# Latent and attention orders rearranged, and the waiting matmuls on constants removed, in a two-layer decoder on eight cores

### What is the reference?

```python
for i in range(2):                                   # layer 0: latent attention, layer 1: window attention
    sh_m, sc_m, g_m, sh_f, sc_f, g_f = split(silu(c) @ ada_w[i] + ada_b[i])
    h = x * (1 + sc_m) + sh_m
    y = mla_mixer(h) if i == 0 else swa_mixer(h)
    x = layer_norm(ALPHA * x + g_m * y)
    h = x * (1 + sc_f) + sh_f
    y = (silu(h @ w_gate) * (h @ w_up)) @ w_down
    x = layer_norm(ALPHA * x + g_f * y)

# mla_mixer: lat = h @ w_in is cut into q_lat (384), kv_lat (256), k_rope (64)
#   q = rms_norm(q_lat) @ w_q_b       8 heads, 128 plain + 64 rotated columns
#   kv = rms_norm(kv_lat) @ w_kv_b    8 heads, keys 128 + values 128
#   causal softmax over all 1024 keys, then @ w_o
# swa_mixer: 16 query heads, 4 key heads of 64, a window of 128 keys, a learned sink per head
```

### What does the change do?

It does two things. First, the orders of DVE, ACT and POOL in the latents and in attention are changed: the first half of h is split before the second is scaled; `split(3)` moves behind `round_h(1)` on ACT and behind `split_h(1)` on DVE; the work on group 3 (`scale_h(3)`, `round_h(3)`, `split_h(3)`) moves behind the normalisation of the first four latents and behind `qt_lo`; the first six `add_vec` move to later places; `split(7)` goes ahead of both `rotate_q`; nine instead of eleven adds stand before attention, the last of them behind `rotate_q(1)`; in attention the place "probs1" has an add in heads 1 to 7 instead of 0, 1, 3, 5, 7. POOL's first `load_vec` waits for the first half of h instead of for the first fold, and its loads for "probs1" move to the block of t = 0. Second, `keep_clock` and all its calls are removed.

```diff
-EARLY = KC + 3
+EARLY = KC + 1
-    ... ("probs1", (0, 1, 3, 5, 7)), ...
+    ... ("probs1", range(1, 8)), ...
@@ tensor @@
-            def keep_clock(count, bank):
-                for _ in range(count):
-                    pe.matmul(ps[:, bank, 0:2 * P], ident[:], band[:].rearrange("p a n -> p (a n)"), start=True, stop=True,
-                              skip_group_check=True)
-            def h_transposes(t, s, bank, beside=0):
+            def h_transposes(t, s, bank):
                 for i in range(2):
-                    if i:
-                        keep_clock(beside, bank + 1)
                     pe.wait_ge(h_ok[t], 2 * s + i + 1)
...
                     if u == 1 and layer == 0:
-                        keep_clock(22, 7)
                         h_transposes(1, 0, 2)
...
             h_transposes(0, 0, 4)
-            keep_clock(8, 7)
             feed_forward(0)
...
-            keep_clock(9, 7)
-            h_transposes(0, 1, 6, 4)
-            keep_clock(5, 5)
+            h_transposes(0, 1, 6)
...
-            keep_clock(8, 7)
             h_transposes(1, 1, 2)
...
-            keep_clock(4, 2)
             pe.wait_ge(sk_round, 4)
...
             pe.wait_ge(skt_copied, 2)
-            keep_clock(4, 2)
             pe.wait_ge(skl_copied, 2)
...
                     pe.wait_ge(sqt_copied, 4)
-                    keep_clock(14, 7)
                     window_scores(2)
-                    keep_clock(6, 7)
                 pe.wait_ge(sp_ok, j + 1)
...
-            keep_clock(20, 5)
-            h_transposes(0, 2, 4, 8)
+            h_transposes(0, 2, 4)
             feed_forward(1)
@@ scalar @@
             split(2)
+            round_h(1)
             split(3)
-            round_h(1)
...
             rms_root(slice(0, 4), KVRANK, 6)
-            round_h(3)
             for c in range(QC):
                 act.activation(qt_hi[:, c, :], ...)
             round_kr(0)
+            round_h(3)
             kv_squares(4)
@@ vector @@
-            def split_h(g):
-                for i in range(2):
+            def split_h(g, halves=range(2)):
+                for i in halves:
                     dve.tensor_tensor(h_lo[g % 2][:, cs, :], ...).then_inc(h_split, 1)
-                    if g:
-                        add_vec(2 * g + i - 2)
+                    if g > 1:
+                        add_vec(2 * g + i - 4)
...
             split(0)
+            split_h(0, (0,))
             scale_h(0, 1)
-            split_h(0)
+            split_h(0, (1,))
             split(1)
             scale_h(1, 0)
             split(2)
-            split(3)
             scale_h(1, 1)
             split_h(1)
+            split(3)
...
             copy_kv(2)
-            scale_h(3, 0)
-            scale_h(3, 1)
             copy_kv(3)
             norm_kv(0)
-            split_h(3)
             for c in range(QC):
                 dve.scalar_tensor_tensor(qt_lo[:, c, :], ...)
             rest_kr(0)
+            scale_h(3, 0)
+            scale_h(3, 1)
             copy_kv(4)
+            split_h(3)
             copy_kv(5)
             latent_out(0)
-            add_vec(6)
+            add_vec(4)
             split(4)
             copy_kv(6)
-            add_vec(7)
+            add_vec(5)
             copy_kv(7)
             norm_kv(1)
             rest_kr(1)
             split(5)
             split(6)
             latent_out(1)
-            for s in range(KC, EARLY):
+            for s in range(6, EARLY - 1):
                 add_vec(s)
...
+            split(7)
             rotate_q(0)
-            split(7)
             rotate_q(1)
+            add_vec(EARLY - 1)
             rest_q(2)
@@ gpsimd @@
-            pool.wait_ge(fold0_mm, 1)
-            load_vec(0)
+            pool.wait_ge(h_split, 1)
             clear_vec(0)
-            for s in range(1, KC - 1):
+            for s in range(KC - 1):
                 load_vec(s)
...
-                    for place in (("max0",), ("probs1", "max1", "values"))[t]:
+                    for place in (("max0", "probs1"), ("max1", "values"))[t]:
```

More of the change, by code:

```diff
@@ L57 @@
 DVE_VECS = [(1, 1), (1, 0), (1, 2), (1, 4), (1, 3), (1, 5)]
-EARLY = KC + 3
+EARLY = KC + 1
 VEC_AT = {}
 for _h in range(8):
-    for _place, _heads in (("max0", range(8)), ("probs1", (0, 1, 3, 5, 7)), ("max1", (0, 2, 4, 6, 7)), ("values", (2, 4, 6))):
+    for _place, _heads in (("max0", range(8)), ("probs1", range(1, 8)), ("max1", (0, 2, 4, 6, 7)), ("values", (2, 4, 6))):
         if _h in _heads:
```

### Where does the old version spend its time?

One profiled execution on the slowest core, in us unless ns is written; L12 is line 12 of the kernel. 1 busy time (PEld: TensorE's weight loads), 2 busy tenths in 40 slices (PEclk: granted clock), 3 DMA queues, 4 the chain that ended last, 5 costly groups with the idle time before them and its releaser, 6 DMA issues.

```text
span 695.1 us, 8030 instructions; the slowest of 8 cores (678.8 to 695.1 us)
## 1 busy us (share of the span) xinstructions
PE 598.1 (86%) x3018; PEld 496.2 (71%) x3018; DVE 547.3 (79%) x640; ACT 314.9 (45%) x430; POOL 157.9 (23%) x189
## 2 busy tenths in 40 slices
PE   0259586879999999789989999999999889999894
PEld 0259585769888987667768778778777657788683
DVE  4779877577788774986689888888788859799986
ACT  2044351554555442253314344344346756777671
POOL 7910120031222114446111114110000220008300
PEclk9999888998999999999999999999999999999997
DMA  8994736124242218926999997997552853899920
GB/s 253 344 297 123 248 131 220 52 91 152 83 146 76 92 61 261 337 93 227 326 315 297 345 327 289 336 321 276 183 230 86 314 218 122 296 329 341 380 105 30
DMA packets 29706, 152.15 MB, mean 219 GB/s; under 512 B 3890, under 2 KB 3938, under 8 KB 18660
## 3 DMA queue, kind: packets, MB, share of 16 engines
q1 hardware_dynamic: 16420, 105.40, 43.8%
q0 software_dynamic: 13248, 46.24, 19.6%
HBM read 151.10 MB, written 0.52 MB: 218 GB/s over the span
## 4 chain that ended last, share of the span: by engine, by line
PE 55%; DVE 22%; DMA 13%; ACT 4%; issue 4%; POOL 2%; SPq 0%; DVEq 0%; ACTq 0%; POOLq 0%
PE ps L403 16%; PE ps L405 16%; PE ps L404 15%; DVE w_lo L1276 8%; DMA ada_raw<-in_ada_w 7%; DMA ada<-in_ada_w 3%; DMA ln_b<-in_ln 2%; PE ps L585 2%; DVE acc L1315 2%; PE ps L637 1%; DVE xg L1322 1%; DVE ht L1580 1%; DVE ht L1578 1%; DVE acc L1298 1%; ACT w_hi L932 1%
## 5 line engine op out<-in xcount | busy, mean ns | idle before, releaser
L1276 DVE TENSOR_TENSOR w_lo<-w_raw,w_hi 128x2048 fp32r<-128x2048 f32 (+2 forms) x89 | 208.1, 2344 | 40.4 <-ACT w_hi L932 39.6
L932 ACT ACTIVATE w_hi<-w_raw 128x2048 fp32r<-128x2048 f32 (+2 forms) x89 | 165.4, 1872 | 27.6 <-PE ps L405 27.6
L403 PE MATMUL ps<-w_hi,ht_hi 128*128 128x512 f32 x296 | 121.9, 412 | 10.3 <-DVE w_lo L1276 7.3
L405 PE MATMUL ps<-w_hi,ht_lo 128*128 128x512 f32 x296 | 116.4, 393 | 0.0
L404 PE MATMUL ps<-w_lo,ht_hi 128*128 128x512 f32 x296 | 116.2, 393 | 0.0
L403 PEld LDWEIGHTS ps<-w_hi,ht_hi 128*128 128x128 f32 x296 | 55.9, 189 | 27.4 <-DVE w_lo L1276 6.6
L405 PEld LDWEIGHTS ps<-w_hi,ht_lo 128*128 128x128 f32 x296 | 56.0, 189 | 12.2
L404 PEld LDWEIGHTS ps<-w_lo,ht_hi 128*128 128x128 f32 x296 | 56.0, 189 | 11.5 <-issue 1.2
L1884 POOL DMA_DIRECT2D ada_raw<-in_ada_w x48 | 26.0, 542 | 126.4 <-DVE acc L1603 79.1
L403 PE MATMUL ps<-w_hi,ft_hi 128*128 128x512 f32 x132 | 51.8, 392 | 2.1 <-DVE w_lo L1276 1.0
L405 PE MATMUL ps<-w_hi,ft_lo 128*128 128x512 f32 x132 | 51.5, 390 | 0.0
(11 more groups left out here) (277 smaller groups left out, 1337.3 us busy)
## 6 DMA issues: line engine op xcount, KB each, us to landing
w_raw<-in_w_gu SPq DMA_DIRECT2D x44, 1024.0 KB, 8.1
ada_raw<-in_ada_w POOLq DMA_DIRECT2D x80, 512.0 KB, 6.7
w_raw<-in_w_dn SPq DMA_DIRECT2D x22, 1024.0 KB, 8.2
ada<-in_ada_w SPq DMA_DIRECT2D x16, 512.0 KB, 11.2
w_raw<-in_w_o SPq DMA_DIRECT2D x8, 1024.0 KB, 6.7
w_raw<-in_w_qkv SPq DMA_DIRECT2D x6, 1024.0 KB, 6.0
xg<-in_xt SPq DMA_DIRECT2D x4, 1024.0 KB, 11.6
w_raw<-in_w_qb SPq DMA_DIRECT2D x3, 768.0 KB, 9.6
```

The source lines that it names most:

```text
L403: pe.matmul(out, stat[0], mov[0], start=first, stop=False, skip_group_check=True)
L405: return pe.matmul(out, stat[1], mov[0], start=False, stop=last, skip_group_check=True)
L932: act.activation(w_hi[SLOT[n]][:, 0:width], land[LAND[n]][:, 0:width], ACT.Copy).then_inc(w_rounded, 1)
L1276: dve.tensor_tensor(w_lo[SLOT[n]][:, 0:width], land[LAND[n]][:, 0:width], w_hi[SLOT[n]][:, 0:width].bitcast(F32), ALU.subtract).then_inc(w ...
```

### How long did it take before?

| | us |
|---|---|
| two runs of the kernel before | 693.66 and 708.35, median 701.0 |
| the profiled execution | 696.88 |
| its span on the slowest core (core 2) | 695.1 |
| spans of the cores | 678.8 to 695.1 |
| PE busy in the span | 598.1 (86%) |
| DVE busy in the span | 547.3 (79%) |
| ACT, POOL busy | 314.9 (45%), 157.9 (23%) |

### What did the forecast say?

TensorE (55% of the chain) was taken as the bound wherever its operands are ready, its waits as winnable. 696.9 - 12.7 (orders) - 1.5 (tail) + 3.5 (fillers) = 686.2 us, given as 686, range 678 to 698.

### Faster or slower?

The kernel now needs 1.7% less time.

| | before | after |
|---|---|---|
| median | 705.9 us (10 runs) | 687.8 us (11 runs) |
| ratio | | 0.983, 95% interval 0.978 to 0.989 |
| the profiled execution | 696.9 us | 685.8 us |
| span on the slowest core | 695.1 us (core 2) | 684.0 us (core 3) |
| spans of the cores | 678.8 to 695.1 us | 671.8 to 684.0 us |

The changed kernel is faster, by 1.1 to 2.3%, so whether by more than 2% is open. Predicted were 686 us, between 678 and 698. In some executions, of either kernel, both cores of a pair (0 and 1, 2 and 3, and so on) run at a granted clock of 0.81 for about 160 us, which lengthens their span by some 10 us; so the experiments also give the mean span of the slower core of those pairs in which neither core was held so, with its standard error, and from the exponentials on traces are compared only where both had such a stretch or neither.

A forecast was written before the change was run, and what follows sets the result against it.

The forecast's parts named there:

- The latents, first wait: TensorE's 7.1 us wait for qt_lo goes, some 4.2 us for group 3 remain; gain 4.0 us, bounds 2.5 and 5.3.
- The latents, second wait: Around the rotations values come 9.0 us earlier, 1.9 lost to low clock; head 0 scores 7.1 us earlier, bounds 5 and 9.
- Attention: At head 1 TensorE's 4.0 us wait shrinks to about 0.8, following matmuls speed up; gain 5.6 us, bounds 3.2 and 6.
- The tail: After attention core 2 loses 9.8 us against core 0; closer cores gain 1.5 us, bounds 0 and 9.8.
- A sign that was met: Prediction wrong if time from last exponentials to the end, 444.6 us on core 2, changes by over 5 us.
- The fillers: Removing 112 constant matmuls from later waits lets the clock fall at some places; cost 3.5 us, bounds 0 and 19.6.
- Tiles that stay late: Rival: vector tiles still end DVE's waits in latents and attention, leaving about 2 us of the orders; 698.4 us, chance 0.12.
- Falls of the clock at the bare places: Rival: all seven former filler places fall to low clock on the path, 2.8 us each; 702.3 us, chance 0.10.
- The third rival: Fillers were worth nothing and cores stop losing time to each other, half of 9.8 us back; 679.3 us, chance 0.18.

The follow-up runs named there:

- group3_early: Changed kernel with group 3's work put back ahead of the first latents' normalisation and qt_lo; slower core 685.6 ± 1.0 us (four pairs), ratio 0.997.
- adds_undone: Changed kernel with its adds in the latents and POOL's first loads put back as before; slower core 688.5 us against 684.8, ratio to before 0.992.
- rows_later: Changed kernel with load_rows(2) moved behind the first 28 late tiles; slower core 680.2 us against 684.8, ratio to before 0.966.
- orders_alone: Changed kernel with all 112 keep_clock fillers put back; slower core 684.0 ± 1.0 us (5 pairs), ratio to before 0.989.
- all_filled: Changed kernel with the 112 old fillers plus 24 ahead of latent 6 and 22 ahead of the third values bank; slower core 677.8 us, ratio to before 0.965.

### Why was the prediction right, and where it was not?

The time came out as predicted. The mechanism held for the waits that were to go or shrink, and for the clock behind them; the steps below were mis-sized or put down to the wrong move.

- **The latents, first wait.** What was to be seen was there: the transposes run at once, then 3.55 us of waiting ended by `h_lo` (predicted 4.2), with latent 6 starting at 81.70 (83.3). But the 4.0 us were put down to the new order of `qt_lo` and group 3, and undoing that order alone costs only about 1 us (`group3_early`). Undoing the adds' places costs 4.6 us at the scores (`adds_undone`), above all through the two that no longer stand in split_h(1), ahead of everything; of this the working priced only the waits at 79.23 and 82.73 and the third add ahead of the rotations.
- **The latents, second wait.** Predicted: second rotation near 112, then 4.1 us of waiting and cold matmuls, scores near 128. Measured on the eight cores: 109.0 to 111.7, 4.2 us, and 124.1 to 127.7. On core 2 the scores come 8.5 us sooner after `hmod` (97.5 and 89.0 us), predicted 7.1; in the mean over the cores 6.3.
- **Attention.** Predicted 5.6 us; from the first exponentials to the end of the last, the cores need 111.9 us before and 106.5 after in the mean, 5.4 us. The wait shrank to 0.6 us, where 0.8 us was to stay, and the matmuls behind it run at 1.00.
- **The tail.** The prediction took 1.5 us of gain, as cores that come closer would lose less to each other. There is none: the mean time from the last exponentials to the end grows by 3.4 us, and the missing fillers explain only 2.5 of them. The later core of a pair still loses, and about half of what it loses is the wait for late tiles that `rows_later` takes away (4.6 of 10 us); coming closer does not help. The trace of before had it: the same adds waited 6.8 us on core 2 there and not at all on core 0, and the working went by the totals alone.
- **A sign that was met.** The prediction called itself wrong if the 444.6 us of core 2 from the last exponentials to the end changed by over 5 us. They became 438.1, but core 3 went from 436.0 to 447.4: the later core of that pair changed places. The slower core of the four pairs takes 443.2 us before and 446.0 after in the mean, 2.8 more.
- **The fillers.** Predicted 3.5 us, measured 2.4 by the spans and 2.5 by the traces. By place: first feed-forward 0.2 (predicted 0.5), its end and the projections behind it 0.3 (0.7), window attention 1.0 (0.8), second feed-forward 1.2 (1.5), as means over the eight cores between steps that both kernels have.
- **The sums.** Four of the working's sums do not follow from their terms. The second wait's give 9.5 us for 9.0, attention's 5.8 for 5.6, and the 48 matmuls with 4.8 us at half clock 9.6 for 9.2. At half clock throughout, those 48 would take 14.4 us, so the lower bound of the first wait is a loss of 1.1 us and not a gain of 2.5.
- **The rivals.** Tiles that stay late did not happen before head 2. Falls of the clock at the bare places did happen, four or five per core and not all seven, and mostly off the path: together they cost 2.5 us and not 19.6. The third rival (fillers worth nothing, cores apart no more) failed in both halves.

With the orders at 692.7 less 682.4 (20 pairs with fillers), 10.3 us, in place of 14.2 with the tail, and the fillers at 2.4 in place of 3.5, the errors partly cancel: 7.9 in place of 10.7. That the median met 686 us so closely is in part luck. Stretches at 0.81 count in every median, and the prediction did not know of them: in the first comparison 1 of 48 pairs of the changed kernel had one, and in the later job 10 of 28, where the same kernel's median is 697.8 us, at the edge of the range. Of the kernel before, 87 of 136 pairs had one in the two later jobs. So the 18 us between the medians of the first comparison are more than the change itself brings; whether it also makes the stretches rarer is open.

### What carries over to other kernels?

Where an edit moves two things at once, price each as if it were undone alone: here the reordering that one would notice was worth 1 us, and the adds that moved with it 4.6. Such prices overlap, so don't expect them to add up to the whole. A DMA that nobody needs for 200 us can still cost, if it is issued ahead of a burst that somebody waits for; look for the group of instructions that waits on one core and not on its neighbour. Matmuls on constants pay in a wait when the work behind it is TensorE's own, as 46 of them in the latents did (3.5 us), and hardly where another engine sets the pace behind it, as in the first feed-forward (0.2 us).

### What did the runs show of the hardware?

Two levels of the clock were expected, and a third was not. In `orders_alone`, core 2:

```profile
119.00:253.00 134.00, 131.62 (x739) 119.27 (x739) 96.30 (x143) 65.19 (x117) 28.33 (x37) 0.81 0.30 99
```

TensorE stands at 0.81 here, on core 3 at the same time, and not on cores 0 and 1 of the same die; the stretch runs from about 94 to 253 us, and a second one on the same two cores from 307 to 465. It is a level of its own and not a mix of the two others: each of seven pieces of 2 us inside it, from 122 to 242 us, shows 0.81. The Trainium skill (TensorE: Matmul & The Clock Gate, "Seeing it yourself") tells of a current limit that takes a whole die to 13/16 of the clock once three of its cores run dense matmuls, and holds it while the load lasts. The level agrees; here it took two cores of four, ended after about 160 us while the matmuls went on, and was absent from 47 of 48 pairs of the changed kernel in the first comparison. How often it comes differs by kernel: in the job that ran them side by side it took 35 of 68 pairs of the kernel before, 10 of 28 of the changed one, 52 of 56 of `group3_early`, 8 of 32 of `rows_later` and 1 of 24 of `all_filled`. So the ratios of the table hold it, and the mean spans do not. What sets it off was not tried.

POOL's first loads were priced at nothing, and they cost DVE time. In `adds_undone` they run beside the first scaling of h, here DVE and POOL on core 3:

```profile
37.91 2.65 DVE L1305 TENSOR_SCALAR xg<-xg,hmod 128x256 f32<-128x256 f32 x4
...
43.29 1.37 DVE L1305 TENSOR_SCALAR xg<-xg,hmod 128x256 f32<-128x256 f32 x4
...
37.83 0.65 POOL L1803 DMA_DIRECT2D ada_raw<-in_ada_w  x1 [5.04 <-PE ps L419]
38.49 0.96 POOL L1807 MEMSET acc<- 128x1024 f32 x1
```

The same four steps take 2.65 us beside POOL's DMA issue and memset, and 1.37 us alone. One of them makes the difference: the first lasts 1.69 us in place of 0.40 and ends at 39.60, just behind the memset (39.45), while the other three take 0.40 each, the last two of them beside the next DMA issue. In the changed kernel POOL starts later and its memset meets a step of the second scaling, which takes 2.08 us for its four: 0.6 us less is lost. The Trainium skill (SBUF — State Buffer, "SBUF: two separate sides") has GpSimd and DVE, in some of DVE's modes, share one pair of ports that either takes as a lock for a whole instruction, which fits; no run took POOL's work away by itself.
